# Gated linear attention: head sums in column groups, one-row spreads, and within-chunk products in blocks of one chunk

### Which function is being tuned?

```python
# per head; chunks of 64 tokens; dk = 64, dv = 128
q_dec, k_inv = q * exp(b), k * exp(-b)          # b: running sum of the log gate in a chunk
a       = where(causal, q_dec @ k_inv.T, 0)     # 64 x 64, inside a chunk
o_intra = a @ v
o_inter = q_dec @ state_before_chunk            # state: dk x dv, carried from chunk to chunk
o_gla   = o_intra + o_inter                     # (4 heads, 512, 128)
o_gla   = rms_norm(o_gla, gain)                 # over the 128 channels of each head
o_gla   = o_gla * silu(gr)
```

### What does the change do?

Three parts. (1) Scores and the within-chunk outputs are made per chunk of 64 tokens, in blocks of 64 contraction rows or 64x64 outputs, where they were made per tile of 128. The outputs accumulate in two turns, one before and one after the products with the states, so that the two row halves write different banks at any one time. (2) The four sums of squares go into the four 32-row groups of one bank, with 32 columns of ones each; one Ln and one Exp serve all heads. Four products with one row of ones each then spread a head's row over 128 rows of the head's bank, and VectorE multiplies from that bank. (3) The order changes: the sums stand one half projection later, the spreads one further; ScalarE copies the first head tile before the Ln; VectorE does the four norm multiplies in pairs and the gate multiplies later; the first attention scores wait for the norm multiplies that empty banks 4 and 5.

```diff
 ScalarE
-            for g in range(GLA_H):
-                act.wait_ge(gla_sums_done, g + 1)
-                nc.scalar.activation(sq_gla[g], ps[4 + g][:], ACT.Ln, bias=const[:, C_EPS:C_EPS + 1],
-                                     scale=1.0 / GLA_DV).then_inc(gla_ln, 1)
             move_tile(0, 0)
-            def root_gla(g):
-                act.wait_ge(gla_ln, g + 1)
-                nc.scalar.activation(sq_gla[g], sq_gla[g], ACT.Exp, scale=-0.5).then_inc(gla_rstd, 1)
+            act.wait_ge(gla_sums_done, 1)
+            nc.scalar.activation(sq_gla[0], ps[4][:], ACT.Ln, bias=const[:, C_EPS:C_EPS + 1],
+                                 scale=1.0 / GLA_DV).then_inc(gla_ln, 1)
+            act.wait_ge(gla_ln, 1)
+            nc.scalar.activation(sq_gla[0], sq_gla[0], ACT.Exp, scale=-0.5).then_inc(gla_rstd, 1)
...
-            for g in range(GLA_H):
-                root_gla(g)
             move_tile(0, 1)
 VectorE
             def gla_head_norm(g):
                 o = o_gla[g][:]
-                dve.wait_ge(gla_rstd, g + 1)
+                dve.wait_ge(gla_spread_done, g + 1)
                 dve.wait_ge(og_copied, g + 1)
-                nc.vector.tensor_tensor(o, o, sq_gla[g], ALU.mult).then_inc(gla_half, 1)
+                nc.vector.tensor_tensor(o, o, ps[4 + g][:], ALU.mult).then_inc(gla_half, 1)
...
-            def gla_channel(g):
+            rotate(0)
+            for g in range(2):
                 gla_head_norm(g)
-                gla_gated_output(g)
-            rotate(0)
-            gla_channel(0)
             rotated(0)
-            gla_channel(1)
+            for g in range(2, GLA_H):
+                gla_head_norm(g)
             rotate(1)
-            gla_channel(2)
+            gla_gated_output(0)
+            gla_gated_output(1)
             rotated(1)
+            gla_gated_output(2)
             split_next(U + 9, 0)
...
                 if k == 0:
-                    gla_channel(3)
+                    gla_gated_output(3)
 TensorE
             def gla_scores(p, banks):
-                for t in range(ST):
-                    tok = slice(t * P, (t + 1) * P)
+                for c in range(NCH):
+                    tok = slice(c * CHUNK, (c + 1) * CHUNK)
+                    out = slice(CHUNK * (c % 2), CHUNK * (c % 2) + CHUNK)
                     for e in range(2):
                         r = GLA_DK * e
-                        last = nc.tensor.matmul(ps[banks[e]][:, tok], projT[r:r + GLA_DK, T_GK + p, tok],
+                        last = nc.tensor.matmul(ps[banks[e]][out, tok], projT[r:r + GLA_DK, T_GK + p, tok],
                                                 projT[r:r + GLA_DK, T_GQ + p, tok], start=True, stop=True)
...
-            def gla_output(p):
-                pe.wait_ge(ag_out, 2 * p + 2)
-                pe.wait_ge(state_done, 2 * (NCH - 1))
-                for g in (2 * p, 2 * p + 1):
-                    for t in range(ST):
-                        tok = slice(t * P, (t + 1) * P)
-                        nc.tensor.matmul(ps[4 + g][:, tok], v_gla[:, t, g * P:(g + 1) * P], att_g[g][:, tok],
-                                         start=t == 0, stop=False, skip_group_check=True)
+            def gla_within(p, turn):
+                for t in range(ST):
+                    for e in ((1, 0) if turn else (0, 1)):
+                        g, rows = 2 * p + (e ^ turn), slice(CHUNK * e, CHUNK * e + CHUNK)
+                        tok = slice(t * P + CHUNK * e, t * P + CHUNK * e + CHUNK)
+                        last = nc.tensor.matmul(ps[4 + g][:, tok], v_gla[rows, t, g * P:(g + 1) * P], att_g[g][rows, tok],
+                                                start=t == 0 and turn == 0, stop=turn == 1, skip_group_check=True)
+                        if turn and t == ST - 1:
+                            last.then_inc(og_done, 1)
+            def gla_across(p):
                 for c in range(1, NCH):
                     tok = slice(c * CHUNK, (c + 1) * CHUNK)
                     for e in range(2):
                         r = GLA_DK * e
                         last = nc.tensor.matmul(ps[4 + 2 * p + e][:, tok], state[p][r:r + GLA_DK, c, :],
                                                 projT[r:r + GLA_DK, T_GQ + p, tok],
-                                                start=False, stop=c == NCH - 1, skip_group_check=True)
+                                                start=False, stop=False, skip_group_check=True)
                         if c == NCH - 1:
-                            last.then_inc(og_done, 1)
+                            last.then_inc(og_rows, 1)
...
-            def gla_sums(g):
-                pe.wait_ge(og_squared, g + 1)
-                nc.tensor.matmul(ps[4 + g][:], ones, sq_gla[g], start=True, stop=True).then_inc(gla_sums_done, 1)
-
-            gla_output(0)
-            gla_output(1)
+            def gla_sums():
+                pe.wait_ge(og_squared, GLA_H)
+                for g in range(GLA_H):
+                    last = nc.tensor.matmul(ps[4][32 * g:32 * g + 32, :], ones[:, 0:32], sq_gla[g], start=True, stop=True)
+                last.then_inc(gla_sums_done, 1)
+            def gla_spread():
+                pe.wait_ge(gla_rstd, 1)
+                for g in range(GLA_H):
+                    row = slice(32 * g, 32 * g + 1)
+                    nc.tensor.matmul(ps[4 + g][:], ones[row, :], sq_gla[0][row, :],
+                                     start=True, stop=True).then_inc(gla_spread_done, 1)
+
+            pe.wait_ge(ag_out, GLA_H)
+            pe.wait_ge(state_done, 2 * (NCH - 1))
+            for p in range(2):
+                gla_within(p, 0)
+            for p in range(2):
+                gla_across(p)
+            for p in range(2):
+                pe.wait_ge(og_rows, 2 * p + 2)
+                gla_within(p, 1)
             project_heads(0, 0, 0)
-            for g in range(GLA_H):
-                gla_sums(g)
             project_heads(0, 0, 1)
+            gla_sums()
             project_heads(0, 1, 0)
+            gla_spread()
             project_heads(0, 1, 1)
...
-                    pe.wait_ge(gla_ln, 2) # before the first attention scores
+                    pe.wait_ge(gla_half, 2)
...
-                        pe.wait_ge(gla_ln, 4)         # before the first weighing of values
+                        pe.wait_ge(gla_half, 4)
```

More of the change, by code:

```diff
@@ L269, in layer_program @@
         gla_rstd = sem("gla_rstd")
+        gla_spread_done = sem("gla_spread_done")
+        og_rows = sem("og_rows")
         gla_half = sem("gla_half")
@@ L1370, in gla_scores @@
             def gla_scores(p, banks):
-                for t in range(ST):
-                    tok = slice(t * P, (t + 1) * P)
+                for c in range(NCH):
+                    tok = slice(c * CHUNK, (c + 1) * CHUNK)
+                    out = slice(CHUNK * (c % 2), CHUNK * (c % 2) + CHUNK)
                     for e in range(2):
                         r = GLA_DK * e
-                        last = nc.tensor.matmul(ps[banks[e]][:, tok], projT[r:r + GLA_DK, T_GK + p, tok],
+                        last = nc.tensor.matmul(ps[banks[e]][out, tok], projT[r:r + GLA_DK, T_GK + p, tok],
                                                 projT[r:r + GLA_DK, T_GQ + p, tok], start=True, stop=True)
-                        if t == ST - 1:
+                        if c == NCH - 1:
                             last.then_inc(ag_done, 1)
```

### Where does the old version spend its time?

One profiled execution on the slowest core, in us unless ns is written; L12 is line 12 of the kernel. 1 busy time (PEld: TensorE's weight loads), 2 busy tenths in 40 slices (PEclk: granted clock), 3 DMA queues, 4 the chain that ended last, 5 costly groups with the idle time before them and its releaser, 6 DMA issues.

```text
span 978.5 us, 11842 instructions
## 1 busy us (share of the span) xinstructions
PE 966.1 (99%) x4554; PEld 786.1 (80%) x4554; DVE 485.5 (50%) x620; ACT 347.5 (36%) x455; POOL 50.6 (5%) x35
## 2 busy tenths in 40 slices
PE   8999999999999999999999999999999999999997
PEld 6888888888888887888877678788888888888885
DVE  6854443334444456634387658744443234444325
ACT  7322321122222245431556854533322123222313
POOL 0860000000000000000021000000000000000000
PEclk9999999999999999999999999999999999999999
DMA  8232222322321333232111103232222232233212
GB/s 317 86 130 86 75 89 96 108 105 92 123 70 54 97 123 108 84 110 87 44 44 56 60 18 127 86 118 97 86 70 93 96 129 86 86 99 136 86 44 86
DMA packets 16305, 92.63 MB, mean 95 GB/s; under 512 B 1936, under 2 KB 2320, under 8 KB 8080
## 3 DMA queue, kind: packets, MB, share of 16 engines
q1 hardware_dynamic: 15984, 91.89, 26.5%
q10 hardware_dynamic: 288, 0.28, 0.1%
HBM read 90.07 MB, written 2.10 MB: 94 GB/s over the span
## 4 chain that ended last, share of the span: by engine, by line
PE 95%; DVE 2%; ACT 1%; issue 1%; DMA 1%; SPq 0%; DVEq 0%; ACTq 0%
PE bank L1200 30%; PE bank L1201 29%; PE bank L1202 29%; PE bank L1481 1%; PE bank L1511 1%; PE bank L1495 1%; DVE gt L1003 1%; DMA x<-in_xT 1%; PE bank L1273 0%; ACT w_hi L444 0%; PE bank L1403 0%; PE bank L1275 0%; PE bank L1280 0%; PE bank L1225 0%; PE bank L1454 0%
## 5 line engine op out<-in xcount | busy, mean ns | idle before, releaser
L1200 PE MATMUL bank<-h_hi,w_hi 128*128 128x512 f32 x824 | 323.9, 393 | 0.0
L1202 PE MATMUL bank<-h_hi,w_lo 128*128 128x512 f32 x824 | 320.8, 389 | 0.0
L1201 PE MATMUL bank<-h_lo,w_hi 128*128 128x512 f32 x824 | 320.7, 389 | 0.0
L444 ACT ACTIVATE w_hi<-raw 128x2048 fp32r<-128x2048 f32 (+2 forms) x87 | 154.7, 1778 | 335.4 <-PE bank L1202 333.9
L736 DVE TENSOR_TENSOR w_lo<-raw,w_hi 128x2048 fp32r<-128x2048 f32 (+2 forms) x87 | 184.6, 2122 | 89.0 <-ACT w_hi L444 88.8
L1200 PEld LDWEIGHTS bank<-h_hi,w_hi 128*128 128x128 f32 x824 | 154.7, 188 | 35.2 <-issue 2.5
L1202 PEld LDWEIGHTS bank<-h_hi,w_lo 128*128 128x128 f32 x824 | 154.7, 188 | 32.4
L1201 PEld LDWEIGHTS bank<-h_lo,w_hi 128*128 128x128 f32 x824 | 154.7, 188 | 32.3 <-issue 1.0
L782 DVE TENSOR_TENSOR prod<-bank,rstd 128x512 f32<-128x512 f32 x44 | 30.4, 690 | 180.1 <-PE bank L1202 180.1
L1200 PE MATMUL bank<-g_hi,w_hi 128*128 128x512 f32 x272 | 105.8, 389 | 0.0
L1201 PE MATMUL bank<-g_lo,w_hi 128*128 128x512 f32 x272 | 105.8, 389 | 0.0
(11 more groups left out here) (220 smaller groups left out, 864.0 us busy)
## 6 DMA issues: line engine op xcount, KB each, us to landing
raw<-in_up SPq DMA_DIRECT2D x43, 1024.0 KB, 4.8
raw<-in_w_proj SPq DMA_DIRECT2D x8, 1024.0 KB, 4.8
raw<-in_down1a SPq DMA_DIRECT2D x8, 768.0 KB, 4.3
raw<-in_down2a SPq DMA_DIRECT2D x8, 768.0 KB, 4.2
raw<-in_down1b SPq DMA_DIRECT2D x8, 640.0 KB, 3.9
raw<-in_down2b SPq DMA_DIRECT2D x5, 1024.0 KB, 4.7
raw<-in_w_v SPq DMA_DIRECT2D x4, 1024.0 KB, 4.8
raw<-in_w_o SPq DMA_DIRECT2D x4, 1024.0 KB, 4.9
```

Source lines behind the costliest of these rows:

```text
L444: nc.scalar.activation(w_hi[u % 2][:, 0:size], raw[u % 2][:, 0:size], ACT.Copy).then_inc(w_round, 1)
L1200: nc.tensor.matmul(out, a_hi, b_hi, start=first, stop=False)
L1201: nc.tensor.matmul(out, a_hi, b_lo, start=False, stop=False)
L1202: return nc.tensor.matmul(out, a_lo, b_hi, start=False, stop=last)
```

### What were the times without the change?

| What | Value |
|---|---|
| median of 3 runs | 979.89 us (978.77 to 981.38) |
| the profiled execution's own time | 980.29 us |
| its span in the profile | 978.5 us |
| TensorE products (PE), busy | 966.1 us, 99% |
| TensorE weight loads (PEld), busy | 786.1 us, 80% |
| VectorE (DVE), busy | 485.5 us, 50% |
| ScalarE (ACT), busy | 347.5 us, 36% |
| GpSimd (POOL), busy | 50.6 us, 5% |
| mean granted TensorE clock | 0.997 of full speed |
| share of TensorE in the chain that ended last | 95% |

### What was expected?

TensorE, busy 99% of the span, was taken as the bound. Scores 0, outputs 0, sums and spreads -0.5, idle time +0.7, given back -0.5 make -0.3 us on 979.9: 979.6 us, between 977.8 and 981.4.

### Faster or slower?

About level: a run takes 0.22% less time than it did.

The changed kernel takes 976.79 us (976.47 to 978.3 in ten runs) against 979.36 us before in the same ten rounds (978.53 to 981.38); the ratio is 0.9978, with a 95% interval from 0.9969 to 0.9987. The ten times before lie in two groups (978.5 to 978.9 and 979.8 to 981.4 us) and six of those after at 976.5 to 976.8, so the lower groups are 2.1 us apart as well. The profiled execution took 978.14 us with a span of 976.4 us, 2.1 us less than the span before.

A forecast was written before the change was run, and what follows sets the result against it.

The forecast's parts named there:

- Scores: Attention-like score products on TensorE: 16 instructions at 1.16 us per pair become 32 at 1.1 us, so no gain.
- The price of 35 ns: Time per instruction for the new score products, taken from 64x64 weights that ran at 1.96/56 us.
- Within-chunk outputs: Output products on TensorE: 32 instructions at 4.1 us become 64 half-size ones at 64 ns, again 4.1 us.
- Sums and spreads: Eight sum and eight spread instructions on TensorE: 2.9 us together against 3.4 us for sums before, 0.5 below.
- full overlap: Case where the column or row groups run at once: sums and spreads take 0.86 us each, 1.7 together.
- a second pass that holds back the next group: Case where one group's second pass delays the next: sums and spreads take about 2.1 us each, 4.3 together.
- New idle time for Ln, Exp and their table loads: TensorE waits before the spreads, with only 2.7 us of products as cover: about 0.7 us added.
- Given back at the first attention scores by shorter work on ScalarE and VectorE: ScalarE drops six passes of 0.6 to 0.7 us, VectorE's norm multiplies read PSUM: may return some 0.5 us.

### Why was the prediction wrong?

The forecast was 979.6 us (0.3 us less than the kernel before, range 977.8 to 981.4). The kernel took 976.79 us. The direction was right, and so was the view that TensorE's queue is what counts. The sum was wrong in its terms: scores and outputs were put at no gain, and the sums and spreads at too small a one.

**The main cause of the gain is the block form of scores and outputs, which the forecast put at zero.** The kernel before with only these blocks took 977.5 us, ratio 0.9984 to the kernel before (0.9975 to 0.9994), and TensorE reached the first attention scores 1.27 us earlier. With only the sums and spreads changed the time was 977.98 us, ratio 0.9989 (0.9980 to 0.9999). Both together give 0.9978. The two intervals overlap, so that the blocks are the larger part rests on the traces: 1.27 us for them, 0.9 us for the sums with the waits that they give back.

- *Scores, forecast: no gain.* This step failed and is the largest miss, 0.94 us. The price of 35 ns was read from products with 64x64 weights and 128 streamed columns in all four quarters of the array; the new scores stream 64 columns, and the price was carried over without scaling it. Measured: 0.62 us for 32 instructions, 19 ns each, where a set took 1.09 us before. With every block put into the same two quarters, 32 instructions took 1.08 us, so the gain is that four quarters work where two halves did. The Trainium skill, "TensorEngine Tiling (Array Packing)", section "Tiling Modes", lists 64x64 as four independent tiles and 64x128 as two; the trace agrees, 0.62 us for a set in 64x64 blocks and 1.09 us for the same scores with 64x128 weights.
- *Within-chunk outputs, forecast: no gain, 4.1 us before and after.* Nearly right as a difference: 3.86 us before (1.88 + 1.98), 3.71 us after (1.83 + 1.88); the 4.1 us held the drain of the last products. Their weights are 128 columns wide. Scores made with such weights and 64 streamed columns cost 60 ns each, against 34 ns with 64 columns of weights in the same two row halves, so here the width of the weights sets the price. Weight loads are thus not free beside products this short. The products with the states, unchanged but now in one run of 56, went from 3.42 to 3.13 us, which was not foreseen and whose cause no run isolates. Less a gap of 0.09 us ahead of them the stage gained 0.35 us.
- *Sums and spreads, forecast: 2.9 us for both, about half way between full overlap and a second pass that holds back the next group.* Too high. Measured: 1.00 and 1.07 us, 2.07 against 3.43 before, close to the full overlap that the forecast priced at 1.7 us. With all sums in one column group and all spreads from one row group they took 3.55 and 3.63 us. The records show that the second pass holds nothing back: the first passes of all four heads start at 478.75 to 478.77, and the second ones at 479.21. The Trainium skill, "TensorE: Matmul & The Clock Gate", section "Part 3: Packing small matmuls — row/col tiling", has such tiles run at once, with a measured speedup of 3.07 for four row tiles of 512 columns. The trace agrees that they run at once, and its ratios are somewhat higher: 3.63 / 1.07 = 3.4 for the rows and 3.55 / 1.00 = 3.55 for the columns. What the forecast left out is the way into and out of the small products: the weight products around both sets took 0.45 us longer in all.
- *New idle time for Ln, Exp and their table loads, forecast: 0.7 us.* Right: 0.68 us, and the two loads of 1.28 us each are most of the chain. It is still there, and the order is tight on both sides: with the spreads one half projection later that wait vanished, but TensorE waited 1.83 us for the rotated attention heads from VectorE, and the time rose to 978.75 us.
- *Given back at the first attention scores by shorter work on ScalarE and VectorE, forecast: 0.5 us.* Nearly right: the wait of 0.3 us for the rotated heads is gone, and the waits for scores after VectorE's masking pass fell from 2.2 to 1.8 us, 0.7 us together. Both come with the sums and their order alone and not with the blocks alone. Whether fewer passes, the reading from PSUM or VectorE's new order brought them was not tested.

In sum the traces give 0.94 for the scores, 0.35 for the outputs, and for the sums part 1.36 less 0.68 of waiting less 0.45 of entering and leaving the small products, plus 0.7 of waits given back: 2.2 us, against 2.1 between the spans.

### What carries over to other kernels?

Price a small product from a row that has the same contraction rows, weight columns and streamed columns and as many groups of the array at work; a row that differs in one of them has to be scaled, and how depends on the shape. With 64x64 weights in four quarters, halving the streamed columns took the price from 34 to 19 ns; with 64x128 weights it took it only from 68 to 60 ns. Take that price from start to start over a long group, never from a length that holds the last product's drain. Where TensorE is the bound, a contraction over 64 rows gained when the output also took 64 rows, so that four quarters worked (1.09 to 0.62 us per set of scores); with outputs of full width it gained little (3.86 to 3.71 us). A step of ScalarE that stands between two of TensorE's needs its table loads counted.

### What did the runs show of the hardware?

- The time of one float32 instruction was 19 ns with 64x64 weights and 64 columns in four quarters, 34 ns in two quarters, and 60 ns with 64x128 weights and 64 columns.
- Four products with 32 output rows over all 128 contraction rows ran side by side in one bank: their first passes started within 0.02 us, and all eight instructions took 1.00 us against 3.55 us in one column group.
- The granted clock can fall to 1.2 GHz in the middle of a stretch in which TensorE is never idle. After eight one-row products in one row group (3.63 us) the weight products lay 0.43 us apart for some 3.3 us instead of 0.23, at a granted clock of 0.50, which cost about 1.6 us; that these products brought it on is likely from the order of events and was not tested apart. After the wait of 1.83 us of the run with later spreads the clock fell too (0.66 from 496 to 500 us).
- The same fall stands in the profiles of the kernel before and of the changed kernel right after two waits of 1.4 and 0.4 us at the end of attention (0.89 from 548 to 564 us in both). The kernel with only the blocks and the kernel with only the sums have the same two waits and no fall (1.00), so the waits alone do not decide it. Their spans of 975.9 and 976.4 us are therefore not to be set beside 978.5 and 976.4; their ratios and stage times are.
- Of the gate multiplies on VectorE in the changed kernel, the two that ran while GpSimd worked on the rotation took 1.79 and 1.78 us, and the two others 0.74 us each.
